# Last output panel of a float32 transformer step: final two weight chunks by token tile, then norm, residual and store by token tile

**Profile.** How to read it: one execution, slowest core, us unless ns; L and a number is a source line. 1 busy time by engine, 2 the same in 40 slices (tenths; PEclk the granted TensorE clock), 3 DMA queues, 4 the chain that set the end, 5 groups by cost and what they waited for, 6 DMA issues and landing times.

```text
span 2299.5 us, 32304 instructions
## 1 busy us (share of the span) xinstructions
PE 2264.5 (98%) x14211; PEld 2026.6 (88%) x14211; DVE 1207.9 (53%) x1164; ACT 946.2 (41%) x900; POOL 12.3 (1%) x34
## 2 busy tenths in 40 slices
PE   7999999999999999999999999999999999999997
PEld 7988778999988899988899987889998889999886
DVE  5688665545444354545445544555546444545444
ACT  5453564444433343433333334534435333344332
POOL 1000000000000000000000000000000000000000
PEclk9999999999999999999999999999999999999999
DMA  8445435666555566555555444555665555665553
GB/s 257 153 156 167 154 128 186 199 183 182 184 191 193 183 183 182 184 193 184 188 181 171 164 163 150 175 191 165 183 183 186 196 186 183 185 184 187 195 183 128
DMA packets 210844, 412.12 MB, mean 179 GB/s; under 512 B 12740, under 2 KB 12832, under 8 KB 210096
## 3 DMA queue, kind: packets, MB, share of 16 engines
q1 hardware_dynamic: 210304, 409.89, 55.3%
q0 software_dynamic: 432, 0.62, 0.2%
HBM read 408.39 MB, written 2.10 MB: 179 GB/s over the span
## 4 chain that ended last, share of the span: by engine, by line
PE 98%; DVE 1%; ACT 1%; DMA 0%; issue 0%; DVEq 0%; SPq 0%; ACTq 0%
PE bank L1680 16%; PE bank L1681 16%; PE bank L1682 16%; PE bank L1694 15%; PE bank L1697 15%; PE bank L1696 15%; PE bank L1769 1%; PE bank L1709 1%; PE bank L1794 0%; PE bank L1803 0%; PE bank L1888 0%; PE bank L1862 0%; PE bank L1781 0%; PE bank L1773 0%; PE bank L1795 0%; DMA G<-in_g_mix_dram 0%
## 5 line engine op out<-in xcount | busy, mean ns | idle before, releaser
L930 DVE TENSOR_TENSOR wl<-raw,wh 128x2048 fp32r<-128x2048 f32 x380 | 870.2, 2291 | 647.7 <-ACT wh L494 645.3
L494 ACT ACTIVATE wh<-raw 128x2048 fp32r<-128x2048 f32 x380 | 726.6, 1913 | 724.4 <-DMA raw<-in_mlp_w_dram 263.8
L1694 PE MATMUL bank<-XH,wh 128*128 128x256 f32 x2880 | 818.4, 284 | 0.0
L1697 PE MATMUL bank<-XH,wl 128*128 128x256 f32 x2880 | 813.2, 282 | 0.0
L1696 PE MATMUL bank<-XL,wh 128*128 128x256 f32 x2880 | 810.8, 282 | 0.0
L1696 PEld LDWEIGHTS bank<-XL,wh 128*128 128x128 f32 x2880 | 547.9, 190 | 0.6 <-issue 0.5
L1694 PEld LDWEIGHTS bank<-XH,wh 128*128 128x128 f32 x2880 | 544.4, 189 | 3.6 <-issue 2.1
L1697 PEld LDWEIGHTS bank<-XH,wl 128*128 128x128 f32 x2880 | 543.3, 189 | 0.0
L1682 PE MATMUL bank<-wh,hl 128*128 128x512 f32 x1024 | 404.5, 395 | 0.0
L1681 PE MATMUL bank<-wl,hh 128*128 128x512 f32 x1024 | 404.4, 395 | 0.0
L1680 PE MATMUL bank<-wh,hh 128*128 128x512 f32 x1024 | 402.2, 393 | 0.0
(11 more groups left out here) (302 smaller groups left out, 818.9 us busy)
## 6 DMA issues: line engine op xcount, KB each, us to landing
raw<-in_mlp_w_dram SPq DMA_DIRECT2D x128, 1024.0 KB, 5.4
raw<-in_w_up_dram SPq DMA_DIRECT2D x64, 1024.0 KB, 5.5
raw<-in_w_down_dram SPq DMA_DIRECT2D x64, 1024.0 KB, 5.1
raw<-in_fox_w_in_dram SPq DMA_DIRECT2D x48, 1024.0 KB, 5.1
raw<-in_w_in_dram SPq DMA_DIRECT2D x44, 1024.0 KB, 5.0
raw<-in_w_out_dram SPq DMA_DIRECT2D x16, 1024.0 KB, 5.0
raw<-in_fox_w_out_dram SPq DMA_DIRECT2D x16, 1024.0 KB, 5.1
G<-in_norm_g_dram SPq DMA_DIRECT2D x4, 1024.0 KB, 5.7
```

Of the source, the lines that this page charges most:

```text
L494: act.activation(wh[:, j, :, :], raw[:, j, :, :], ACT.Copy).then_inc(hi_ready, 1)
L930: dve.tensor_tensor(wl[:, j, :, :], raw[:, j, :, :], wh[:, j, :, :].bitcast(F32), ALU.subtract)\
L1694: pe.matmul(o, sh, mh, start=first and kk == 0 and f % 2 == 0, stop=False, skip_group_check=True)
L1697: mm = pe.matmul(o, sl, mh, start=False, stop=last and kk == 3, skip_group_check=True)
```

**Old kernel.**

| what | before |
|---|---|
| time, median of 3 runs | 2299.94 us (2298.53 to 2301.85) |
| profiled execution: its span, which is the time that its page gives | 2299.5 us |
| PE busy | 2264.5 us, 98% |
| DVE busy | 1207.9 us, 53% |
| ACT busy | 946.2 us, 41% |
| chain that ended last | PE 98%, DVE 1%, ACT 1% |

**Computes.**

```python
h = sqrelu_mlp(rmsnorm_2(x, norm_g[i, 2]), mlp_w1[i], mlp_w2[i])   # square(relu(h @ w1)) @ w2, D_FF = 8192
x = x + rmsnorm_2(h, norm_g[i, 3])                                 # mean of squares over 2048 features, per token
```

**Change tried.** Panel 3 of the last MLP half leaves its chunks 6 and 7 out of the common loop. TensorE takes all slices of both chunks for token tile 0, tells this with a semaphore of its own, and then takes all of both chunks for tile 1. Panel sum, square sum, mean, root, gain, reciprocal and residual sum then run on one token tile at a time, and each 128x512 piece of the output has a store of its own (eight stores of 256 KB in place of four of 512 KB).

```diff
--- before.py
+++ after.py
@@ -200,6 +200,12 @@
         hl_ready = sem("hl_ready")
         out_stored = sem("out_stored")
         x_final = sem("x_final")
+        first_tokens = sem("first_tokens")
+        tail_summed = sem("tail_summed")
+        tail_squared = sem("tail_squared")
+        tail_mean = sem("tail_mean")
+        tail_root = sem("tail_root")
+        tail_inverse = sem("tail_inverse")
         step = {n: sem(n) for n in (
             "ki_var", "ki_std", "ki_rows", "scores_used",
             "qk_var", "qk_std", "qk_normed", "logits_ready", "exp_ready", "probs_ready",
@@ -411,11 +417,12 @@
                 if n == 0:
                     sp.dma_start(G1[:, :], norm_g[0, 1].unsqueeze(0).broadcast_to([P, D])).then_inc(g1_landed, 16)
             mlp(mlp_w1[0], mlp_w2[0], B_M2, norm_g[0, 3], 4)
-            for q in range(4):
-                sp.wait_ge(x_final, q + 1)
-                sp.dma_start(out[0].rearrange("(t p) n -> p t n", p=P)[:, :, 512 * q:512 * q + 512],
-                             X[:, :, 512 * q:512 * q + 512]).then_inc(out_stored, 16)
-            sp.wait_ge(out_stored, 64)
+            for t in range(NT):
+                for q in range(4):
+                    cols = slice(512 * q, 512 * q + 512)
+                    sp.wait_ge(x_final, 4 * t + q + 1)
+                    sp.dma_start(out[0, t * P:(t + 1) * P, cols], X[:, t, cols]).then_inc(out_stored, 16)
+            sp.wait_ge(out_stored, 128)
 
         def landed(b, j):
 
@@ -910,8 +917,13 @@
             hi(B_M2, 2)
             take_quarter(3, 3)
             mlp(B_M2, O_M2, 2 * UP, 4)
-            squares(4, 3)
-            root(5, 4)
+            for t in range(NT):
+                act.wait_ge(tail_summed, t + 1)
+                act.activation(junk[:, :], HB[:, t, 1536:], ACT.Square, accum_out=ssq[:, t, 3:4])\
+                   .then_inc(tail_squared, 1)
+                act.wait_ge(tail_squared, t + 1)
+                act.wait_ge(tail_mean, t + 1)
+                act.activation(rstd[:, 5, t:t + 1], rstd[:, 5, t:t + 1], ACT.Sqrt).then_inc(tail_root, 1)
 
 
         @block.vector
@@ -1646,18 +1658,31 @@
             low_quarter(3, 3)
             mlp(B_M2, O_M2, 2 * UP, HB, 3)
 
-            add_panel(O_M2 + 2 * O_HALF - 1, B_END - 1, DOWN - 1, HB, rstd[:, 3, :])
-            summed(O_M2 + 2 * O_HALF - 1)
-            mean_square(5, 21).then_inc(var_ready, 1)
-            last_gain(3)
-            inverse_root(5, 4)
-            dve.wait_ge(step["hb_gained"], 4)
-            for q in range(4):
-                cols = slice(512 * q, 512 * q + 512)
-                for t in range(NT):
-                    ins = dve.scalar_tensor_tensor(out=X[:, t, cols], in0=HB[:, t, cols], scalar=rstd[:, 5, t:t + 1],
-                                                   in1=X[:, t, cols], op0=ALU.mult, op1=ALU.add)
-                ins.then_inc(x_final, 1)
+            o = O_M2 + 2 * O_HALF - 1
+            tail = slice(1536, 2048)
+            for t in range(NT):
+                if t == 0:
+                    dve.wait_ge(first_tokens, 1)
+                else:
+                    dve.wait_ge(chunk_used, 4 * B_END)
+                dve.scalar_tensor_tensor(out=HB[:, t, tail], in0=acc[o % 2][t][:, :], scalar=rstd[:, 3, t:t + 1],
+                                         in1=HB[:, t, tail], op0=ALU.mult, op1=ALU.add).then_inc(tail_summed, 1)
+                mine = rstd[:, 5, t:t + 1]
+                dve.wait_ge(ssq_ready, 20)
+                dve.wait_ge(tail_squared, t + 1)
+                after(dve.tensor_reduce(mine, ssq[:, t, :], AX, ALU.add))
+                dve.tensor_scalar(mine, mine, 1.0 / D, EPS, ALU.mult, ALU.add).then_inc(tail_mean, 1)
+                dve.wait_ge(tail_summed, t + 1)
+                dve.tensor_tensor(HB[:, t, tail], HB[:, t, tail], G[:, tail], ALU.mult)\
+                   .then_inc(step["hb_gained"], 1)
+                dve.wait_ge(tail_root, t + 1)
+                dve.reciprocal(mine, mine).then_inc(tail_inverse, 1)
+                dve.wait_ge(tail_inverse, t + 1)
+                dve.wait_ge(step["hb_gained"], 4 + t)
+                for q in range(4):
+                    cols = slice(512 * q, 512 * q + 512)
+                    dve.scalar_tensor_tensor(out=X[:, t, cols], in0=HB[:, t, cols], scalar=mine,
+                                             in1=X[:, t, cols], op0=ALU.mult, op1=ALU.add).then_inc(x_final, 1)
 
 
         @block.tensor
@@ -1669,18 +1694,19 @@
                     for t in range(2):
                         pe.wait_ge(acc_freed[o % 2][t], n)
 
-            def rows(b, j, o_par, first, last, k0, h=XH, l=XL):
+            def rows(b, j, o_par, first, last, k0, h=XH, l=XL, tokens=range(NT), used=chunk_used):
 
                 pe.wait_ge(lo_ready, 4 * b + j + 1)
                 for kk in range(4):
-                    for t in range(NT):
+                    for t in tokens:
                         o = acc[o_par][t][:, :]
                         sh, sl = (z[:, k0 + kk, t * P:(t + 1) * P] for z in (h, l))
                         mh, ml = wh[:, j, kk, :], wl[:, j, kk, :]
                         pe.matmul(o, sh, mh, start=first and kk == 0, stop=False)
                         pe.matmul(o, sh, ml, start=False, stop=False)
                         mm = pe.matmul(o, sl, mh, start=False, stop=last and kk == 3)
-                mm.then_inc(chunk_used, 1)
+                if used is not None:
+                    mm.then_inc(used, 1)
 
             def cols(b, j, o_par, first, last, k0):
 
@@ -1758,9 +1784,17 @@
                             if n == 0:
 
                                 pe.wait_ge(hl_ready, 2 * (u + j) + 4)
+                            if m == 3 and half == 1 and n == DOWN - 1 and j > 5:
+                                continue
                             rows(b + UP + 2 * n + j // 4, j % 4, on % 2, j == 0, j == 7, 4 * j, hh, hl)
                             if half == 1 and m == 1 and n > 0 and j == 3:
                                 turn_quarter(2, n - 1)
+                if m == 3:
+
+                    rows(B_END - 1, 2, on % 2, False, False, 24, hh, hl, [0], None)
+                    rows(B_END - 1, 3, on % 2, False, True, 28, hh, hl, [0], first_tokens)
+                    rows(B_END - 1, 2, on % 2, False, False, 24, hh, hl, [1])
+                    rows(B_END - 1, 3, on % 2, False, True, 28, hh, hl, [1])
 
             def attn_scores(a, h):
                 bk = side_bank(("S", a, h))
```

**Forecast.** TensorE bounds the kernel almost to the end, then a serial tail of 13.5 us follows. Savings of 4.8 us on the path and 0.6 us in the last store, less some 0.3 us of losses, gave 2294.7 us, range 2292.6 to 2297.2.

**After the run.** Run time stayed within half a per cent, down by 0.24%.

The changed kernel takes 2294.76 us (median of 10 runs, 2293.16 to 2296.34); the kernel before, in 10 runs, 2300.3 us (2298.53 to 2302.14). The ratio is 0.9976, 95% interval 0.9967 to 0.9984: 5.5 us or 0.24% faster.

What follows compares the result with a forecast made beforehand.

Steps and rivals of the forecast that it cites:

- faster: Whole kernel: the case of a gain over 0.2% (4.6 us), given a chance of 0.72.
- a sum of 5.4 us: Serial tail: 4.8 us of VectorE and ScalarE work off the path plus 0.6 us from the last store.
- the 0.3 us that it allowed for losses: Tail: some 0.3 us may be lost to VectorE's thin slack between the tiles and to extra hand-overs.
- one panel sum and one square: Tail behind the last matmul: tile 1 saves one panel sum (0.7 us) and one square (0.75 us).
- one gain: Tail behind the last matmul: one gain in place of two, saving 0.65 us.
- four residual sums: Tail behind the last matmul: four residual sums leave the path, 5.39 / 2 = 2.7 us saved.
- Tile 0's chain: Under tile 1's 24 matmuls: sum 0.7, squares 0.9, mean to residual 1.0, residual sums 2.7; 5.3 us, ending near 2285.8.
- The last store: End of the span: half of 512 KB at some 390 GB/s, 0.6 us less, if small stores keep that rate.
- The way to slower: TensorE's last 48 matmuls: 0.40 us each instead of 0.23, 8.2 us more, about 2303 us; held unlikely, slower 0.02.
- about the same: Whole kernel: the case of a change within 0.2% (4.6 us), given a chance of 0.26.

**Why the prediction was right.**

The prediction was 2294.7 us, faster. It took 5.2 us off the 2299.94 us then known: a sum of 5.4 us and some of the 0.3 us that it allowed for losses. Measured: 2294.76 us against 2300.3 us, 5.5 us; the trace gives 5.4 us in the tail. The mechanism and the sum held. That the time was met within 0.1 us is luck: the median of the kernel before rose by 0.4 us with more runs, and the losses did not come.

**Main cause.** Before, both token tiles were handed over with the last matmul, and VectorE and ScalarE then worked through both: from the start of the last matmul to the end of the span it took 13.9 us. Now the last 24 matmuls belong to tile 1, and tile 0's whole chain (sum, squares, root, gain, residual) runs under them: 8.5 us are left. Three kernels show that it is this overlap. With the tail by token tile but TensorE's old order, 14.1 us and 2300.9 us in all; with TensorE's new order but the tail for both tiles together, 14.0 us and 2300.25 us; with a head start of 12 matmuls instead of 24, 11.2 us. The changed kernel has 8.5 us and 2294.76 us. Neither half alone gives a gain that can be measured, and the gain follows the length of the overlap.

**What leaves the path.** The prediction took off one panel sum and one square (1.45 us), one gain (0.65) and four residual sums (2.7), 4.8 us in all. Between the first panel sum behind the last matmul and the end of the last residual sum the trace has 10.13 us before and 5.40 after, 4.73 us less: 1.47 up to the start of the mean, 0.61 from there to the first residual sum, 2.65 in the residual sums. Each of the three is within 0.05 us of its forecast.

**Whether tile 0 is done in time.** Tile 0's chain was forecast to take 5.3 us, from 2280.5 to 2285.8, and to leave VectorE free 0.2 us before tile 1's panel sum could start. It took 5.58 us (2277.77 to 2283.35), against 24 x 0.23 = 5.6 us of matmuls. The missing part is mostly in one place: from the start of the mean to the first residual sum it is 1.23 us (2279.38 to 2280.61), forecast 1.0, as tile 0's gain starts 0.24 us after the start of the mean's last step, where tile 1's starts 0.08 us after it. The cause of this gap is open; it is the same in all four kernels with the tail by token tile. Panel sum and squares took 1.61 us (forecast 1.6), the residual sums 2.74 (2.7). This step was sized too small, and came out harmless only because 24 matmuls are as long as the chain. Where VectorE starts tile 1 without waiting (with TensorE's old order, and with 12 matmuls of head start) the chain is 5.50 us, so the slack is 0.08 us. The 0.3 us set aside for lost slack and hand-overs did not occur.

**The last store.** The forecast was 0.6 us, from half the bytes at 390 GB/s; half of the 1.35 us that it took for 512 KB is 0.67, so its own working gave nearer 0.7, and the sum nearer 5.5. From the end of the last residual sum to the end of the span it is 3.33 us before and 2.65 after, 0.68 us. The mechanism is only in part confirmed: 512 KB stores put back into the changed kernel, with rows of 4 KB where the kernel before had 2 KB, cost 0.43 us. The median time from issue to landing was 2.9 us for the 512 KB stores of the kernel before, 2.3 us for those of 256 KB and 2.7 us for 512 KB with the longer rows. The Trainium skill, "DMA: Bandwidth & Descriptors", section "Anatomy of one DMA — SWDGE (gpsimd) path", gives a DMA issued by GpSimd a fixed part of about 2 us, most of it the confirmation of the last write, beside bytes over 436 GB/s. By these figures of the Trainium skill the estimate is 2.6 us for 256 KB and 3.2 us for 512 KB, 0.6 us apart. These stores were issued by SyncE and landed 0.3 us sooner than that, and the measurement decides; the 0.6 us between the sizes agree.

**The way to slower.** The rival was that 24 matmuls in a row to one bank lose the 0.23 us pitch and run at 0.40 us each, 8.2 us more for the 48 matmuls concerned. The pitch stayed at 0.23 us, in the changed kernel and with the order alone. Three in a row had shown it already in the kernel before.

**The size of the range.** The forecast parted "faster" from "about the same" at 0.2% (4.6 us). A sum of 5.4 us lay close over this bound, and the interval of the measured ratio, 0.16% to 0.33% of gain, still reaches across it. That faster was given a chance of 0.72 and not more was due to the spread of the runs, and that spread is real: it comes from ahead of the tail, as the last section shows.

**What to carry to other kernels.**

- A serial tail behind the last matmul is shortened by letting one part of the output finish early, but here only with both edits together: the producer's order, and the consumers' work by part. Cost the early part's chain and give it a head start at least as long (here 5.5 us of chain, 24 matmuls of 0.23 us); with 12 matmuls instead, a head start 2.8 us shorter, the tail was 2.7 us longer.
- When the gain is a fifth of a per cent, cut both traces at the last instruction that the change leaves alone and compare only what is behind. Whole spans here differed by 8.1 us, the tails by 5.4.

**What the runs showed of the hardware.**

TensorE's granted clock after a short idle differs from one execution to the next, and that moves the end of kernels whose code ahead of the tail is the same. Between 316 and 320 us TensorE waits three times, 2.4 us in all (0.40, 0.73 and 1.28). The windows of 5 us of the kernel before (busy us of PE, PEld, DVE, ACT and POOL, then granted clock, DMA share, GB/s):

```profile
315.00:320.00 5.00, 2.96 (x23) 2.28 (x21) 4.79 (x12) 4.99 (x15) 0.00 (x0) 1.00 0.64 210
320.00:325.00 5.00, 4.62 (x14) 3.71 (x15) 4.09 (x5) 2.65 (x3) 0.00 (x0) 0.66 0.00 0
```

The same windows of the kernel after:

```profile
315.00:320.00 5.00, 2.58 (x21) 1.93 (x19) 4.79 (x13) 4.99 (x15) 0.00 (x0) 1.00 0.65 210
320.00:325.00 5.00, 5.00 (x22) 4.10 (x23) 3.88 (x4) 2.25 (x3) 0.00 (x0) 1.00 0.00 0
```

In the first the clock is at its lower level (1.2 GHz) for a part of the window, a mean of 0.66 of full speed, and 14 matmuls start instead of 22; in the second it stays at 2.4 GHz. A longer wait of 4.7 us follows at about 1552 us, for the norm ahead of the second MLP. Windows of 4 us of the kernel before, and then after:

```profile
1556.00:1560.00 4.00, 2.86 (x14) 2.86 (x15) 3.33 (x6) 1.46 (x3) 0.00 (x0) 0.50 0.31 118
1560.00:1564.00 4.00, 4.00 (x24) 3.73 (x23) 2.89 (x3) 2.51 (x3) 0.00 (x0) 0.66 0.00 0
```
```profile
1556.00:1560.00 4.00, 3.79 (x23) 3.58 (x22) 2.22 (x4) 3.35 (x4) 0.00 (x0) 0.71 0.00 0
1560.00:1564.00 4.00, 4.00 (x36) 4.00 (x36) 4.00 (x5) 0.62 (x2) 0.00 (x0) 1.00 0.00 0
```

The same three matmuls can be found in every trace. This table has how much later than in the changed kernel they start, in us, and the granted clock from 320 to 325 us:

| kernel | matmul at 316 us | clock, 320 to 325 us | first matmul after the wait at 1552 us | last matmul |
|---|---|---|---|---|
| changed kernel | 0 (315.81) | 1.00 | 0 (1555.24) | 0 (2282.91) |
| head start of 12 matmuls | 0 | 1.00 | 0 | 0 |
| stores of 512 KB in the changed kernel | 1.1 | 1.00 | 1.1 | 1.5 |
| tail by token tile, old order | 1.4 | 1.00 | 1.4 | 1.9 |
| before | 0.4 | 0.66 | 1.9 | 2.7 |
| new order, old tail | 0.8 | 0.66 | 2.4 | 3.4 |

The two executions with the lower clock lose 1.5 and 1.6 us between 316 and 1555 us, and the four without it lose nothing. So of the 2.7 us between before and after, 0.4 are there by 316 us, 1.5 come with this dip and 0.8 after the longer wait, where the clock is back later in the kernel before.

The change does not bring this about: code ahead of the tail is the same, and each kernel shows the spread by itself. The 27 executions of the kernel before in the series of the experiments fall at 2298.42 to 2298.74 us (nine), 2299.77 to 2300.20 (seven) and 2300.90 to 2301.94 (eleven); the nine lowest have a mean granted clock of 0.997, all but one of the others 0.996. The ten executions of the changed kernel fall at 2293.16 to 2293.34 (three), 2294.61 to 2294.80 (four) and 2295.45 to 2296.34 (three). Each of the changed kernel's groups lies 5.2 to 5.5 us, by medians, under the like group of the ten executions of the kernel before that it was compared with. No two executions of one kernel were traced, so that the groups are dips that fell or did not fall is argued from these times and clocks.

The Trainium skill, "TensorE: Matmul & The Clock Gate", section "What's actually happening", describes this: the clock is throttled after idleness and released by activity, and how many matmuls run at the lower level varies from run to run of one kernel. The windows behind the two waits agree with the first, and the spread of one kernel's times fits the second.

VectorE's scalar_tensor_tensor of 128x512 lasts 0.75 us, but neighbours in a row start 0.66 us apart: two take 1.41 us, four 2.74 and eight 5.39. A row of x2 or x8 divided by its count (0.70, 0.67) is therefore less than what one costs that stands alone or ends a chain.
